# Running-sum decays and norms from gram diagonals in a four-branch decoder trunk

**Trace summary.** One profiled execution on the slowest core, in us unless ns is written; L12 is line 12 of the kernel. 1 busy time (PEld: TensorE's weight loads), 2 busy tenths in 40 slices (PEclk: granted clock), 3 DMA queues, 4 the chain that ended last, 5 costly groups with the idle time before them and its releaser, 6 DMA issues.

```text
span 2907.2 us, 44304 instructions
## 1 busy us (share of the span) xinstructions
PE 2860.5 (98%) x16588; PEld 2495.0 (86%) x16588; DVE 2027.3 (70%) x3257; ACT 1559.0 (54%) x2353; POOL 418.4 (14%) x637
## 2 busy tenths in 40 slices
PE   7999999999999999999999999999999999999998
PEld 6799889988988888888888899889988888888887
DVE  6888888888875555555568888888888754555454
ACT  6566656665664444444556556655665644444443
POOL 3223132313200000000011232123211000000000
PEclk9999999999999999999999999999999999999999
DMA  6676777677766666665646766676667666666655
GB/s 164 155 180 164 178 175 180 164 178 174 182 180 195 192 194 195 193 192 184 194 123 171 178 171 174 174 178 172 174 174 177 186 193 192 195 190 196 195 181 166
DMA packets 637222, 521.41 MB, mean 179 GB/s; under 512 B 26576, under 2 KB 504592, under 8 KB 636880
## 3 DMA queue, kind: packets, MB, share of 16 engines
q1 hardware_dynamic: 613376, 483.46, 58.2%
q0 software_dynamic: 22816, 34.00, 6.7%
q10 hardware_dynamic: 816, 1.12, 0.1%
HBM read 487.02 MB, written 2.10 MB: 168 GB/s over the span
## 4 chain that ended last, share of the span: by engine, by line
PE 62%; issue 27%; DVE 6%; DVEq 2%; ACT 1%; POOL 1%; DMA 1%; ACTq 0%; POOLq 0%
PE PJ L1812 40%; PE S L1812 16%; PE RA L1812 3%; PE GB L1812 2%; DVE w_lo L1227 1%; DVE mix L1379 1%; POOL gnorm L596 1%; POOL w_lo L510 0%; DVE region L1414 0%; ACT w_lo L661 0%; DVE region L1417 0%; DVE region L1416 0%; DVEq L1418 0%; DVEq L1425 0%; DVE region L1424 0%
## 5 line engine op out<-in xcount | busy, mean ns | idle before, releaser
L1227 DVE TENSOR_TENSOR w_lo<-raw_w,w_hi 128x1024 fp32r<-128x1024 f32 (+1 forms) x912 | 1055.6, 1160 | 688.9 <-ACT w_hi L663 656.8
L663 ACT ACTIVATE w_hi<-raw_w 128x1024 fp32r<-128x1024 f32 x912 | 964.2, 1058 | 806.9 <-PE PJ L1812 357.6
L1812 PE MATMUL PJ<-h_parts,w_hi 128*128 128x256 f32 (+1 forms) x3840 | 941.3, 326 | 2.4 <-DMA w_lo<-raw_w 1.5
L1812 PE MATMUL PJ<-w_hi,h_parts 128*128 128x512 f32 x2304 | 747.8, 395 | 2.0 <-DVE h_parts L1716 2.0
L1812 PE MATMUL PJ<-h_parts,w_lo 128*128 128x256 f32 x2560 | 719.8, 281 | 0.0
L1812 PEld LDWEIGHTS PJ<-h_parts,w_hi 128*128 128x128 f32 x3840 | 639.2, 191 | 62.9 <-issue 8.5
L1812 PEld LDWEIGHTS PJ<-w_hi,h_parts 128*128 128x128 f32 x2304 | 432.8, 188 | 89.9 <-DVE h_parts L1716 2.4
L1812 PEld LDWEIGHTS PJ<-h_parts,w_lo 128*128 128x128 f32 x2560 | 487.0, 190 | 0.0
L1812 PE MATMUL PJ<-w_lo,h_parts 128*128 128x512 f32 x1152 | 449.0, 390 | 0.0
L1812 PE MATMUL S<-w_hi,h_parts 128*128 128x512 f32 x1152 | 368.5, 389 | 0.0
L1812 PEld LDWEIGHTS S<-w_hi,h_parts 128*128 128x128 f32 x1152 | 216.2, 188 | 44.9
(11 more groups left out here) (379 smaller groups left out, 3454.9 us busy)
## 6 DMA issues: line engine op xcount, KB each, us to landing
raw_w<-w_in SPq DMA_DIRECT2D x576, 512.0 KB, 3.9
raw_w<-w_in SPq DMA_DIRECT2D x512, 128.0 KB, 2.8
raw_w<-w_branch SPq DMA_DIRECT2D x128, 512.0 KB, 4.7
raw_w<-w_out SPq DMA_DIRECT2D x64, 512.0 KB, 4.2
w_lo<-raw_w POOLq DMA_DIRECT2D x112, 256.0 KB, 4.2
raw_w<-s_glu_w SPq DMA_DIRECT2D x16, 512.0 KB, 4.6
ret_decay<-c_ret POOLq DMA_DIRECT2D x16, 128.0 KB, 3.8
out<-x_tok SPq DMA_DIRECT2D x4, 512.0 KB, 4.0
```

The lines of the kernel that those rows point to most:

```text
L663: A_(w_hi[i % RING][:, :, :], raw_w[i % RING][:, :, :], ACT.Copy).then_inc(hi_ready, 1)
L1227: TT(w_lo[i % RING][:, 0:ks, :], raw_w[i % RING][:, 0:ks, :], w_hi[i % RING][:, 0:ks, :].bitcast(f32), ALU.subtract).then_inc(raw_used[i % ...
L1812: return nc.tensor.matmul(o, w, m, start=start, stop=stop)
```

**Starting point.**

- time, median of 3 runs: 2908.76 us (2908.55 to 2908.8)
- the profiled execution: 2908.99 us, span 2907.2 us
- TensorE busy: 2860.5 us (98%)
- VectorE busy: 2027.3 us (70%)
- ScalarE busy: 1559.0 us (54%)
- GpSimd busy: 418.4 us (14%)
- 450 to 550 us: TensorE, VectorE, ScalarE busy: 99.83, 83.40, 62.18 us

**Task.**

```python
# gated DeltaNet, per head, chunks of 128 tokens
q = l2norm(q) * DK ** -0.5;  k = l2norm(k)
g = -exp(a_log) * softplus(a + dt_bias)
gc = cumsum(g)                        # within the chunk
decay[i, j] = exp(gc[i] - gc[j])      # for j <= i, else 0
attn = (q @ k.T) * decay              # and the strict lower part of (beta k) @ k.T * decay is inverted
# S5: bu -> associative_scan of diagonal complex states -> y = Re(C states) + d u
# retention: o = (o - mean) * rsqrt(var + EPS), times silu(gate)
```

**Modification.**

- The gates are widened without a mask (`g_wide`), and two products with the triangle give the running sums along a row (`g_rows`); five products before are two now. VectorE (`decay_logs`) subtracts the column's sum and clips at zero for the two masked decays, and adds the suffix for the third; ScalarE raises all of them.
- The squared norms of the keys are the diagonals of the keys' gram, read by VectorE with an accumulating operation; the queries' norms stay products.
- The keys' gram goes ahead of `project(7)`.
- In units after the first of a layer, `s5_add(1)` goes from ahead of the norms to just ahead of the scans, `s5_turn(1)` ahead of `ahead(4)`, and `ret_finish` behind HGRN's gated output. GpSimd makes retention's inverse root ahead of the decay mask.

```diff
-                    def decays_t():
-                        act.wait_ge(gb_w, gb0 + 1)
-                        A_(dec_t[:, 0:3:2, :], GB[:, 0:2 * P].rearrange("p (a n) -> p a n", a=2), ACT.Exp).then_inc(dec_raised, 1)
-                        A_(dec_t[:, 1, :], GB[:, 2 * P:3 * P], ACT.Exp, bias=unit_cols[:, u, C_SUF0:C_SUF0 + 1]).then_inc(gb_r, 1)
-
-                    def decays_s():
-                        act.wait_ge(gb_w, gb0 + 2)
-                        A_(dec_s[:, :, :], GB[:, 0:2 * P].rearrange("p (a n) -> p a n", a=2), ACT.Exp).then_inc(gb_r, 1)
+                    def decays():
+                        act.wait_ge(dec_logs, n1)
+                        A_(dec_t[:, :, :], dec_t[:, :, :], ACT.Exp).then_inc(dec_raised, 1)
+                        A_(dec_s[:, :, :], dec_s[:, :, :], ACT.Exp, scale=-1.0).then_inc(dec_s_ready, 1)
...
+                    def decay_logs():
+                        dve.wait_ge(gb_w, gb0 + 1)
+                        for a in range(2):
+                            row, at = GB[:, a * P:(a + 1) * P], unit_cols[:, u, C_GC0 + a:C_GC0 + a + 1]
+                            TS(dec_t[:, 2 * a, :], row, at, 0.0, ALU.subtract, ALU.min)
+                            TS(dec_s[:, a, :], row, at, 0.0, ALU.subtract, ALU.max)
+                        TS(dec_t[:, 1, :], GB[:, P:2 * P], unit_cols[:, u, C_SUF0:C_SUF0 + 1], None, ALU.add).then_inc(
+                            gb_r, 1)
+                        dve.drain().then_inc(dec_logs, 1)
...
                         ret_variance(u - 1)
+                        decay_logs()
+                        ret_normalize(u - 1)
                         dve.wait_ge(sincos_ready, n1)
                         s5_turn(0)
-                        ret_normalize(u - 1)
                         ahead(2)
                         s5_add(0)
                         conv_taps(0)
                         ahead(3)
-                        ahead(4)
                         s5_turn(1)
                         conv_taps(1)
-                        ret_finish(u - 1)
+                        ahead(4)
                         ahead(5)
-                        s5_add(1)
-
-                    dve.wait_ge(gb_w, gb0 + 3)
-                    TS(gnorm[:, :], GB[:, 0:4], EPS, None, ALU.add).then_inc(gb_r, 1)
+
+                    dve.wait_ge(ga_w, ga0 + 1)
+                    for a in range(2):
+                        STT(vt[:, :], GA[:, a * P:(a + 1) * P], 1.0, ident, ALU.mult, ALU.mult,
+                            accum_out=gnorm[:, a:a + 1])
+                        dve.drain()
+                    TS(gnorm[:, 0:2], gnorm[:, 0:2], EPS, None, ALU.add)
+                    dve.wait_ge(gb_w, gb0 + 2)
+                    TS(gnorm[:, 2:4], GB[:, 0:2], EPS, None, ALU.add).then_inc(gb_r, 1)
...
                     if u:
+                        s5_add(1)
                         s5_scan(0)
                         ahead(9)
                         s5_scan(1)
...
                     gated_heads(h_o, HA, h_ms, 1)
                     dve.drain().then_inc(ha_r, 1)
+                    if u:
+                        ret_finish(u - 1)
                     s5_back(5)
...
-                    def g_decay_t():
-                        pe.wait_ge(cols_ready, l1)
+                    def g_rows():
                         pe.wait_ge(spread_ready, n1)
                         pe.wait_ge(gb_r, gb0 + 1)
                         for a in range(2):
-                            MM(GB[:, a * P:(a + 1) * P], g_later[:, a, :], upto)
-                        MM(GB[:, 2 * P:3 * P], g_bc, upto).then_inc(gb_w, 1)
+                            last = MM(GB[:, a * P:(a + 1) * P], g_wide[:, a, :], upto)
+                        last.then_inc(gb_w, 1)
-                    def g_decay_s():
-                        pe.wait_ge(gb_r, gb0 + 2)
-                        for a in range(2):
-                            last = MM(GB[:, a * P:(a + 1) * P], upto, g_later[:, a, :])
-                        last.then_inc(gb_w, 1)
+                    def g_norms():
+                        pe.wait_ge(conv_done, cv0 + 2)
+                        pe.wait_ge(gb_r, gb0 + 2)
+                        for a in range(2):
+                            last = MM(GB[:, a:a + 1], gq2[:, a * P:(a + 1) * P], ones[:, 0:1])
+                        last.then_inc(gb_w, 1)
...
                     def g_gram_k():
+                        pe.wait_ge(conv_done, cv0 + 1)
                         gdn_bank(0)
...
                         g_turn(u - 1)
+                        g_rows()
                         project(1)
-                        g_decay_t()
                         r_out(u - 1)
                         project(2)
                         s_bu_all()
-                        g_decay_s()
                         project(3)
                         r_turn(u - 1)
                         project(4)
                         project(5)
                         project(6)
+                        g_gram_k()
                         project(7)
                     g_norms()
-                    g_gram_k()
                     project(8)
```

More of the change, by code:

```diff
@@ L123 @@
 NCOL = 7
-GA_N, GB_N, HA_N, RA_N, SA_N = 20, 4, 11, 3, 4
+GA_N, GB_N, HA_N, RA_N, SA_N = 20, 3, 11, 3, 4
 INPUTS = ['x', 'positions', 'norm_w', 'w_in', 'gdn_conv_w', 'gdn_a_log', 'gdn_dt_bias', 'gdn_norm_w',
@@ L262, in trunk_kernel @@
         gate_s = mix[:, :, :].rearrange("p (a b) n -> p a (b n)", a=2)
-        g_later = in_work(2, P)
-        g_bc = sq[:, 2, :]
+        g_wide = in_work(2, P)
         dec_t = in_work(3, P)
@@ L390, in trunk_kernel @@
         spread_ready, dec_raised, dec_masked = sem("spread_ready"), sem("dec_raised"), sem("dec_masked")
+        dec_logs, dec_s_ready = sem("dec_logs"), sem("dec_s_ready")
         conv_staged, conv_summed, conv_done = sem("conv_staged"), sem("conv_summed"), sem("conv_done")
@@ L584, in _ @@
                                 add_raw(i, n1 - 1)
+                    else:
+                        pool.wait_ge(r_var_ready, n1 - 1)
+                        nc.gpsimd.tensor_tensor(r_rs[:, :], r_rs[:, :], mhalf[:, 0:2], ALU.pow).then_inc(r_rs_ready, 1)
                     pool.wait_ge(dec_raised, n1)
@@ L587, in _ @@
                                             upto.unsqueeze(1).to_broadcast([P, 2, P]), ALU.mult).then_inc(dec_masked, 1)
-                    if u:
-                        pool.wait_ge(r_var_ready, n1 - 1)
-                        nc.gpsimd.tensor_tensor(r_rs[:, :], r_rs[:, :], mhalf[:, 0:2], ALU.pow).then_inc(r_rs_ready, 1)
                     if u:
@@ L745, in spread_gates @@
                     for a in range(2):
-                        A_(g_later[:, a, :], after, ACT.Copy, scale=gate_g[:, a, ds(v, 1)])
-                    A_(g_bc, ones[:, :], ACT.Copy, scale=gate_g[:, 1, ds(v, 1)])
+                        A_(g_wide[:, a, :], ones[:, :], ACT.Copy, scale=gate_g[:, a, ds(v, 1)])
                     act.drain().then_inc(spread_ready, 1)
@@ L847, in _ @@
                         ahead(3)
-                        silu_conv(0, gk2)
+                        silu_conv(0)
                         act.wait_ge(g_ready, l1)
@@ L854, in _ @@
                         ahead(5)
-                        act.wait_ge(gdn_qkv_used, n1)
-                        decays_t()
+                        decays()
                         if n == 0:
@@ L859, in _ @@
                         ahead(6)
-                        decays_s()
                         silu_conv(1, gq2)
@@ L928, in _ @@
                     act.drain().then_inc(ha_r, 1)
-                    act.wait_ge(gb_w, gb0 + 4)
+                    act.wait_ge(gb_w, gb0 + 3)
                     for a in range(2):
@@ L1545, in _ @@
                     dve.wait_ge(ga_w, ga0 + 1)
-                    dve.wait_ge(gb_r, gb0 + 3)
+                    dve.wait_ge(dec_s_ready, n1)
                     for a in range(2):
@@ L1988, in g_values @@
                         pe.wait_ge(conv_done, cv0 + 3)
-                        pe.wait_ge(gb_r, gb0 + 4)
+                        pe.wait_ge(gb_r, gb0 + 3)
                         for a in range(2):
```

**Outcome.** About level: a run takes 0.37% more time than it did.

The changed kernel takes 2918.71 us (median of 5 runs, 2918.32 to 2920.41) where the kernel before takes 2908.55 us: a ratio of 1.0037, 95% interval 1.0027 to 1.0048. It is slower by about 10 us, on the other side of what was forecast.

A forecast was written before the change was run, and what follows sets the result against it. TensorE was taken to bound the units: 2908.8 less 18.4 (ten instructions, 16 units) less 5 (wait at L1550) plus 15 us (wait at the HGRN scores) gave about 2900 us, range 2886 to 2910.

The forecast's parts named there:

- the wait at HGRN's scores: First HGRN scores: moved S5 sums delay them about 1.3 us against 0.3 us margin; about 15 us over 14 units.
- What TensorE saves: Ten instructions of 0.115 us off each of 16 units, 18.4 us, plus most of the 5.1 us wait at L1550.
- VectorE's new decay and diagonal work: Five small operations on decay rows and two on gram blocks: fall mostly where VectorE waits anyway; no cost put.
- The step that failed: New place of the last retention product: falls mostly where VectorE waits anyway; no cost put in the sum.
- The step not looked at: First units of a layer: no term of their own; the 1.15 us saving was multiplied by all 16 units.
- The rival that was named: VectorE late at following scores too, TensorE waits 2 us in 14 units, L1550 wait kept: 2918 us; slower 0.10.

**Why the prediction was wrong.**

**The main cause.** The change does save TensorE's time, 1.70 us in each of the 14 units that are not first in a layer. But two pieces of VectorE's work (the second S5 sums and retention's last product) now stand where VectorE has no time to spare, and TensorE waits for it: 1.45 us per unit at HGRN's scores and 0.63 us per unit at retention's scores. That is 24.5 us saved and 29.1 us lost. The first unit of layer 2 loses 4.8 us more. With the moves alone in the kernel before, it took 2932.4 us against 2908.5 us; with retention's product at another place of VectorE's order the changed kernel took 2908.8 us instead of 2918.7 us; with the S5 sums left out as well, 2887.4 us.

**How the forecast missed.** 2918.7 us is 18.7 us above the forecast of 2900 us. Retention's product, put at nothing, cost 8.9 us; the wait at HGRN's scores, put at 15 us, cost 20.2 us; the first unit of layer 2, not looked at, cost 4.8 us. These three make 18.9 us.

**What TensorE saves: right.** The prediction took ten instructions of 0.115 us off each of 16 units and most of the 5.1 us that TensorE waited for VectorE at its second group of gram products (the second gram), 23.4 us in all. Measured over 14 units: 24.5 us, of which the run with the moves alone puts about 0.5 us per unit down to that wait and 1.2 us to the ten instructions. With retention's product at another place and the sums left out, these units took 24.6 us less than before, so the saving does reach the time. That VectorE's new decay and diagonal work falls where it waits anyway held too, as long as the sums were away: before, VectorE waited 1.28 and 1.30 us in the part where the new work now stands, and with the change TensorE no longer waits at the second gram in the 14 units.

**The wait at HGRN's scores: right in place, short in size.** The prediction set a delay of 1.3 us against a margin of 0.3 us and took 1.05 us per unit, 15 us. The stretch grew by 1.45 us, 20.2 us in all. The delay was mis-sized: VectorE's way from its wait for TensorE to the end of the first scores grew by 1.58 us, not 1.3 us (the sums took 1.37 us from start to start, and the scans 0.38 us more than before, with a little won back behind them). And 0.08 us of the margin is not there, since TensorE starts that long after VectorE ends. That delays the scores by about 1.35 us; the projection behind them starts 0.10 us later still. The product just ahead of the scores waited 0.3 us of this on the same chain. The profile's own idle time, 0.79 us in the unit read here, shows less than the stretch lost. The Trainium skill ("Perfetto Trace Analysis", section "Tensor Engine Instruction (MATMUL, LD_WEIGHTS)") says that the ends of TensorE's instructions are estimated and not observed; this case agrees, since the starts moved 1.45 us with 0.79 us of idle time shown.

**The step that failed: that the new place of the last retention product lies where VectorE waits anyway.** The prediction put this term at nothing. The product was put ahead of retention's second rotation on VectorE, which TensorE's retention scores need. Before the change the retention scores started at 524.23 us, 0.15 us after that rotation ended (524.08 us): next to nothing to spare. The operation is 0.42 us long and delayed the scores by 0.63 us in the median of the 14 units, 8.9 us in all. Moving it to where VectorE waits for weights gave all of it back (2908.8 us). VectorE does wait behind the rotation (2.53 us before the change), but that lies after the point that TensorE waits for.

**The step not looked at: the first unit of layer 2, 4.8 us.** The forecast read one middle unit and multiplied by 16. In a first unit the decay logs stand behind the S5 sums in VectorE's order, ScalarE waits 3.77 us for them, and the queries' silu and squares wait behind ScalarE. TensorE waited 6.04 us where before it waited 0.4 us there, and from within that wait on the granted clock was 0.50 for 10.3 us, so the next projection took 5.27 us instead of 2.95 us. With ScalarE's silu put ahead of its wait the unit fell only from 102.0 to 100.5 us, with 1.53 and 3.12 us of wait left behind VectorE, while in three runs that leave this unit as it is it took 100.7 to 101.0 us. So VectorE's chain holds most of it; the share of ScalarE's order is not settled.

**The rival that was named.** The prediction's slow case, 2918 us, came close in time by chance: its mechanism was another, VectorE falling behind at the later scores too, with the wait at the second gram kept. That wait went, and the stretch from the second HGRN scores to the last DeltaNet product is the same before and after (42.74 us per unit).

**Not just a wrong place.** With both pieces of VectorE's work back in their old places and the new decays and norms kept, the kernel took 2911.4 us: the waits at the scores went, and 1.36 us of wait came at the second gram. So retention's product had a free place elsewhere, but the sums have none of the two tried. The moves cost 24 us in the kernel before, and 7.4 us (2918.7 less 2911.4) in the changed one. VectorE is 85% busy over a unit, but from near the start of a unit to the first scores it goes almost without a pause after the change (busy 37.6 of 40.3 us, 538.61 to 578.94), and work that is added there is paid by TensorE at one point or the other. The new decay logs, the diagonals, the keys' gram at its new place and the smaller changes of order were not tried one by one.

**What to carry to other kernels.**

- The time to spare of an operation is the distance from its engine's next release to the moment when another engine needs it, and not the idle time that the engine shows somewhere behind. Before an operation is moved, look up every consumer that stands behind its new place, and take the margin of each.
- An engine that is 85% busy over a unit can be all but full in a part of it (here 37.6 of 40.3 us). A trade of TensorE's products for VectorE's operations pays only in a stretch where VectorE waits; here 24.5 us saved came back as 29.1 us.
- A first round can have another order than a middle one: read one of each before multiplying.

**What the runs showed of the hardware.**

Here a long wait cost more than itself. TensorE waited 6.04 us, and from within this wait on the granted clock was 0.50, that is 1.2 GHz instead of 2.4, for 10.3 us; in the kernel before, the same stretch ran at 1.00, and the longest wait ahead of it was 1.71 us. The Trainium skill ("TensorE: Matmul & The Clock Gate", section "What's actually happening") says that the clock falls to 1.2 GHz when the array has been idle; the trace agrees, with 0.50 at the long wait and 1.00 in the middle units, where waits stay near 1 us. A wait need not be long, though: in the changed kernel with both moves undone, one middle unit had a wait of 1.73 us, and the granted clock behind it was 0.50 from 274.1 to 277.3 us.
